# Low parts of 25 weight chunks of a decoder step: from negative copy and accumulating transfer to GpSimd subtraction

### Which function is being tuned?

```python
xn = rmsnorm(x, norm_mix)
proj = xn @ w_in                                     # 1024 -> 9216
a_b, a_c, a_x, b_val, b_glu, q, gate_logits = jnp.split(proj, cuts, axis=-1)
ya, new_a = causal_dwconv(buf_a, a_c * a_x, conv_a_w)          # width 3
ya = (a_b * ya) @ w_out_a
yb, new_b = causal_dwconv(buf_b, b_val * sigmoid(b_glu), conv_b_w)   # width 31
yb = silu(layernorm(yb + conv_b_bias, ln_b_g, ln_b_b)) @ w_out_b
yx = attention(q, mem_k, mem_v) @ w_out_x
g = sigmoid(gate_logits + b_gate).reshape(bsz, t, 3, D_MODEL)
h = x + (g[:, :, 0] * ya + g[:, :, 1] * yb + g[:, :, 2] * yx) @ w_o
h = h + (silu(rmsnorm(h) @ w_ff_gate) * (rmsnorm(h) @ w_ff_up)) @ w_ff_down
```

### What was edited?

`SUB` gets chunks 28 to 52: the cross-attention branch's gate and product (28 to 35), B of the first branch (36 to 39), that branch's gate and product (40 to 47), the second branch's gate (48 to 51) and the first chunk of its product (52). There GpSimd subtracts in two halves, each after the high half, and after the low products of the chunk two before; ScalarE's negative copy and GpSimd's transfer are gone there, and TensorE and the loads wait on the subtraction's semaphore.

```diff
--- before.py
+++ after.py
@@ -52,7 +52,7 @@
     0, 8, 16, 20, 28, 36, 40, 48, 52, 56, 60, 82, 94)
 
 
-SUB = (*range(C_B + 2), C_CX + 2, C_CX + 4)
+SUB = (*range(C_B + 2), C_CX + 2, C_CX + 4, *range(C_X, C_OB + 1))
 OWN = C_OB + 1
 
 
@@ -398,6 +398,15 @@
 
             return 2 * SUB.index(c) + 2
 
+        def last_use(c):
+
+            for first, use in ((C_OB, T["ob0"]), (C_A, T["a"]), (C_BA, T["ba"]), (C_X, T["x"])):
+                if C_GB <= c < C_OB:
+                    return T["gb"] + (2, 4, 7, 9)[c - C_GB]
+                if c >= first:
+                    return use + 2 * (c - first) + 1
+            return T["c1"] if c == C_CX else T[f"cx{c - C_CX}"] + 1
+
         def own(c):
 
             if isinstance(c, int):
@@ -539,7 +548,7 @@
                     if 2 <= c < C_B + 2:
                         pool.wait_ge(acc_done, T[f"kv{c - 2}"] + 1)
                     elif c >= C_B + 2:
-                        pool.wait_ge(acc_done, T["c1" if c == C_CX + 2 else f"cx{c - C_CX - 2}"] + (1 if c == C_CX + 2 else 2))
+                        pool.wait_ge(acc_done, last_use(c - 2) + 1)
                     for s in range(2):
                         ks = slice(s * HK, (s + 1) * HK)
                         pool.wait_ge(w_hi, 2 * c + s + 1)
@@ -578,13 +587,11 @@
                     done(last_use)
                     negative(slot)
 
-            def split_in_loop(i, per_body, c0, j, last_use):
+            def split_in_loop(i, per_body, c0, j):
 
                 act.wait_ge(w_loaded[j % 2], i * (8 * per_body) + 16 * ((c0 + j) // 2 + 1))
                 act.wait_ge(hi_used, i * per_body + (c0 + j - 1))
                 hi_part(j % 2)
-                done(last_use)
-                negative(j % 2)
 
 
             act.wait_ge(stats_clear, 1)
@@ -816,14 +823,14 @@
                 with act.Fori(0, 2) as i:
                     for p in range(2):
                         u0 = i * 8 + (t0 + 4 * p)
-                        split_in_loop(i, 4, c0, 2 * p + 1, u0 - 1)
+                        split_in_loop(i, 4, c0, 2 * p + 1)
                         for j in range(2):
                             done(u0 + j)
 
                             act.wait_ge(acc_read, u0)
                             nc.scalar.activation(two(sg[:, j, 2:SG]), halves(t0 + 4 * p + j), ACT.Sigmoid,
                                                  bias=param(i * 4 + (2 * p + j), row)).then_inc(sig, 1)
-                        split_in_loop(i, 4, c0, 2 * p + 2, u0 + 1)
+                        split_in_loop(i, 4, c0, 2 * p + 2)
 
             act.wait_ge(u_used, 1 + KT)
             gate_stage(T["x"], C_X, R_BG + BR_X, x_sig)
@@ -1779,15 +1786,17 @@
                                             start=start and k == 0 and xs is x[0], stop=False)
                 return last
 
-            def tile_lo(slot, j, use, x, k_at=0, ks=KT, stop=True, loaded=None, low_by_dma=False):
+            def tile_lo(slot, j, use, x, k_at=0, ks=KT, stop=True, loaded=None, low_by_pool=False):
 
 
                 out = acc[use % 4]
                 cols = slice(j * P, (j + 1) * P)
                 if isinstance(loaded, int) and loaded in SUB:
                     pe.wait_ge(w_sub, subtracted(loaded))
-                elif isinstance(loaded, int) and loaded < OWN or loaded is not None and low_by_dma:
+                elif isinstance(loaded, int) and loaded < OWN:
                     pe.wait_ge(w_rest[slot], turn(loaded) * 16)
+                elif loaded is not None and low_by_pool:
+                    pe.wait_ge(w_sub, loaded[0] * (2 * loaded[1]) + subtracted(loaded[2]))
                 elif loaded is not None:
                     pe.wait_ge(w_own, own(loaded))
                 for k in range(ks):
@@ -1826,7 +1835,7 @@
                 last.then_inc(hi_used, 1)
                 for j in range(2):
                     tile_lo(slot, j, static + j, x, loaded=None if j else c,
-                            low_by_dma=not isinstance(c, int) and c[2] < C_F).then_inc(acc_done, 1)
+                            low_by_pool=not isinstance(c, int) and c[2] < C_F).then_inc(acc_done, 1)
 
 
             pe.wait_ge(ident_made, 2)
```

### What does the profiler show before the change?

How to read it: one execution, slowest core, us unless ns; L and a number is a source line. 1 busy time by engine, 2 the same in 40 slices (tenths; PEclk the granted TensorE clock), 3 DMA queues, 4 the chain that set the end, 5 groups by cost and what they waited for, 6 DMA issues and landing times.

```text
span 1096.4 us, 21038 instructions
## 1 busy us (share of the span) xinstructions
PE 1085.4 (99%) x8989; PEld 1079.1 (98%) x8989; DVE 635.3 (58%) x1073; ACT 417.2 (38%) x499; POOL 95.0 (9%) x75
## 2 busy tenths in 40 slices
PE   9999999999999999999999999999999999999997
PEld 9999999999999999999999999999999999999997
DVE  6655677879888664685244664564454554422343
ACT  6643434543334544433447523342232322321221
POOL 3750000003200000000000000000000000000000
PEclk9999999999999999999999999999999999999999
DMA  9957876789887787678776723322323223232202
GB/s 301 286 184 179 212 205 155 223 207 293 248 236 166 188 199 193 159 150 219 172 193 171 239 85 113 116 78 82 109 77 115 77 77 114 87 106 90 94 30 78
DMA packets 129513, 172.86 MB, mean 158 GB/s; under 512 B 4086, under 2 KB 122190, under 8 KB 123926
## 3 DMA queue, kind: packets, MB, share of 16 engines
q1 hardware_dynamic: 98854, 106.99, 30.0%
q0 software_dynamic: 5904, 42.99, 19.6%
q10 hardware_dynamic: 24688, 21.90, 6.5%
HBM read 122.34 MB, written 7.54 MB: 118 GB/s over the span
## 4 chain that ended last, share of the span: by engine, by line
PE 95%; DVE 3%; ACT 1%; POOL 1%; issue 0%; DVEq 0%; ACTq 0%; POOLq 0%
PE acc L1777 57%; PE acc L1795 29%; PE acc L1877 2%; PE acc L1749 2%; PE acc L2119 1%; PE acc L1885 1%; PE acc L1983 1%; PE acc L1959 1%; PE acc L2115 1%; POOL w_l L546 1%; DVE o_acc L1356 0%; DVE ubyb L1191 0%; ACT junk_norm L610 0%; DVE yA L1411 0%; PE acc L2043 0%
## 5 line engine op out<-in xcount | busy, mean ns | idle before, releaser
L1777 PE MATMUL acc<-big_h,w_h 128*128 128x260 f32 x1960 | 397.1, 284 | 0.9 <-DVE ys_st L1652 0.6
L1777 PE MATMUL acc<-big_l,w_h 128*128 128x260 f32 x1960 | 394.2, 283 | 0.0
L1777 PEld LDWEIGHTS acc<-big_h,w_h 128*128 128x128 f32 x1960 | 301.4, 188 | 2.1 <-DVE ys_st L1652 1.1
L1777 PEld LDWEIGHTS acc<-big_l,w_h 128*128 128x128 f32 x1960 | 302.0, 189 | 0.0
L566 ACT ACTIVATE w_h<-w_raw 128x1024 fp32r<-128x1024 f32 x186 | 186.1, 1050 | 183.5 <-PE acc L1777 103.7
L1795 PE MATMUL acc<-big_h,w_l 128*128 128x260 f32 x1960 | 246.1, 283 | 0.0
L1795 PEld LDWEIGHTS acc<-big_h,w_l 128*128 128x128 f32 x1960 | 239.9, 189 | 0.1
L1191 DVE SCALAR_TENSOR_TENSOR ubyb<-ubyb,prm 128x512 f32<-128x512 f32 (+1 forms) x240 | 180.3, 751 | 15.1 <-DVE ubyb L1191 9.4
L1777 PE MATMUL acc<-hg_h,w_h 128*128 128x260 f32 x704 | 142.1, 283 | 0.0
L1777 PE MATMUL acc<-hg_l,w_h 128*128 128x260 f32 x704 | 141.6, 282 | 0.0
L1546 DVE TENSOR_TENSOR w_l<-w_raw,w_h 128x1024 fp32r<-128x1024 f32 x82 | 96.7, 1221 | 66.3 <-PE acc L1795 53.0
(11 more groups left out here) (238 smaller groups left out, 822.1 us busy)
## 6 DMA issues: line engine op xcount, KB each, us to landing
w_l<-w_raw POOLq DMA_DIRECT2D x41, 1024.0 KB, 8.2
w_raw<-in_w_in_dram SPq DMA_DIRECT2D x36, 1024.0 KB, 5.2
w_raw<-in_w_ff_gate_dram SPq DMA_DIRECT2D x11, 1024.0 KB, 5.3
w_raw<-in_w_ff_up_dram SPq DMA_DIRECT2D x11, 1024.0 KB, 5.3
k_st<-in_cache_mem_k_dram ACTq DMA_DIRECT2D x8, 1024.0 KB, 9.1
v_st<-in_cache_mem_v_dram ACTq DMA_DIRECT2D x8, 1024.0 KB, 12.1
w_raw<-in_w_ff_down_dram SPq DMA_DIRECT2D x8, 1024.0 KB, 4.9
w_raw<-in_w_v_dram SPq DMA_DIRECT2D x4, 1024.0 KB, 7.1
```

Source lines behind the costliest of these rows:

```text
L1777: last = M.matmul(out[:, b, 0:HALF], w_h[:, slot, k, cols], xs[:, k_at + k, b * HALF:(b + 1) * HALF], start=start and k == 0 and xs is x[0 ...
```

### What were the times without the change?

| | |
|---|---|
| time, median of 3 | 1099.06 us (1097.52 to 1099.21) |
| the profiled execution: time, span | 1098.13 us, 1096.4 us |
| PE (TensorE matmul) busy | 1085.4 us (99%) |
| DVE (VectorE) busy | 635.3 us (58%) |
| ACT (ScalarE) busy | 417.2 us (38%) |
| POOL (GpSimd) busy | 95.0 us (9%) |
| ACT copy w_l<-w_raw L569 | 41 x 1908 ns |
| POOL DMA issue w_l<-w_raw L550 | 41, 8.2 us from issue to landing |
| POOL subtraction w_l L546 | 22 x 2689 ns (half a chunk each) |

### What was expected?

TensorE was taken to bound the kernel where the change acts. Nothing saved, losses 12 + 5 + 8 + 3 = 28 us, less some 2 for overlap: 26 us slower, 1125 us, range 1106 to 1140, chance of slower 0.90.

### Did it help?

Run time went up by 2.9%.

| | before | after |
|---|---|---|
| time, median | 1098.76 us (1097.52 to 1099.21) | 1130.03 us (1128.44 to 1130.25) |
| span of the profiled execution | 1096.4 us | 1128.4 us |

The ratio after to before is 1.0286 (95% interval 1.0273 to 1.0298): 31 us slower. In the changed kernel most lines stand 7 to 9 further down: the convolution's tap is L1198 (L1191 before), GpSimd's subtraction L555 (L546), the high products L1784 (L1777).

The account below looks back on a forecast made before the run.

Parts of the forecast that it names:

- Nothing is saved: Chunks 28 to 52: the removed negative copy (1.9 us) and transfer (8.2 us) end no wait of TensorE, so saving 0.
- The two engines exclude each other: GpSimd's 50 added subtractions exclude VectorE: each chunk takes up to 4.8 us from VectorE's operations on two SBUF operands.
- A stall of about 12 us at the first product read of the cross-attention stage: Read at 351.81, little room: three chunks' subtractions (14.4 us) fall before it, a stall of about 12 us.
- 1.5 us in each of three later pairs, 5 in all: Later chunk pairs of the cross-attention stage: 14.9 us of taps and 9.6 of subtraction in 23 us, 5 us together.
- About 8 us at the first branch's first product read: Read at 490.35, which had waited only 1.56 us: two chunks' subtractions and earlier lag cost about 8 us.
- 3 us at the end of the layer norm's chain: Layer norm's chain before chunk 52: under 1 us to spare at its end, so about 3 us lost.
- the 2 us taken off for operations that overlap: Taken from the summed loss of 28 us: some 2 us less for overlapping operations, leaving 26 us.
- The rival: GpSimd's subtractions, with about 13 us of slack each, wait in VectorE's pauses; time stays 1099 us; chance within 0.2%: 0.08.

### Why the prediction came true, and which terms missed

The main cause of the 31.3 us: while GpSimd subtracts, VectorE's operations on SBUF operands stand still, and this makes VectorE late at three accumulator reads that TensorE waits for, 3.0 + 9.3 + 12.5 = 24.8 us; matmuls at TensorE's slow clock behind these waits make the other 7.4 us of 32.2 (the spans differ by 32.0). The number that shows it: with GpSimd subtracting one column of 256 in these chunks, all waits and their order kept, the kernel took 1097.84 us against 1098.13 before.

- *Nothing is saved.* Right. The change frees ScalarE of 45 us and the core of 25 transfers, and TensorE was waiting for neither. With 15 of the 25 chunks moved, where VectorE has room, the kernel took 1098.26 us, ratio 1.0002 (0.9993 to 1.0012).
- *The two engines exclude each other.* Right. A tap (one step of VectorE's convolution) of 0.75 us took 2.62 when it met a subtraction, and 1.50 when the subtraction was half as long. The sum charged a chunk's full 4.8 us to VectorE, though; a meeting of a tap and a subtraction cost 1.9 to 2.0, so 3.8 to 4.0 a chunk. The Trainium skill (SBUF — State Buffer, section "SBUF: two separate sides") says that GpSimd and VectorE hold one port pair in turn, each for a whole instruction, and that VectorE needs it for two SBUF inputs. The trace agrees: in the changed kernel the three product reads that fell into a subtraction (at 547.34, 570.44 and 593.51) took 0.70 us each, as elsewhere, while the additions of two SBUF operands right behind them took about 2.26 instead of 0.70.
- *A stall of about 12 us at the first product read of the cross-attention stage.* The size was right: 3.0 + 9.3 us of waiting. Its composition was not as put, and that the sizes met is partly luck: it comes in two waits, the first already at the gate's first chunk, and four chunks' subtractions stand in front of the read instead of three, 8 x 2.0 us instead of 14.4. The fourth gets there because the read is already late. (Three chunks' 14.4 us less the room of 0.7 us between the read and the next gate chunk would have been 13.7, not 12.) With chunks 28 to 31 moved alone the kernel took 1115.04 us, 16.9 more than before.
- *1.5 us in each of three later pairs, 5 in all.* The stall was forecast because 14.9 us of taps and 9.6 of subtraction do not fit into the 23 us of two chunks. Wrong: no wait there. The term that was too large is the price of a meeting. Before the first of these reads no tap met a subtraction at all, and VectorE waited 8.7 us for TensorE. Between the last two (414.80 and 437.89, 23.09 apart) VectorE has no pause: four meetings of 1.87 us are 7.5, and taps and reads are 15.6, together 23.1 us against TensorE's 23.0. It fits by a hair, and what VectorE falls behind, 0.1 us, is within its room.
- *About 8 us at the first branch's first product read.* The place was right, the size too small: 12.5 us. From 497.9 three chunks' subtractions, not two, fall in front of it (six meetings, 12.0 us), the third again because the read is already late, and some 2.4 us of lag come from before. The forecast named that lag but gave it nothing: two chunks' 9.6 us less the 1.56 us that the read had waited are already the 8. With chunks 38 to 43 moved alone the kernel took 1112.72 us, 14.6 more.
- *3 us at the end of the layer norm's chain.* Wrong: no wait. Chunk 52's subtraction does meet the chain, and makes two operations 2.90 us long instead of 0.75. But ScalarE, rid of its negative copy of 1.9 us there, takes the square root sooner, so the chain starts 1.9 us earlier against TensorE (622.1 instead of 591.9 + 32.1 = 624.0), and a pause of 2.4 us that the chain had before its last operations takes up the rest. It is the one place found where the removed work gave VectorE time back.
- *The slow clock was left out of the sum.* It is 7.4 us more of matmul time (2.5, 2.35 and 2.1 us of it are seen in the 64 products behind each of the three waits): around the second of them the granted clock is 0.70 on the mean while TensorE waits and 0.80 in the 11.7 us of full work behind. The Trainium skill (TensorE: Matmul & The Clock Gate, "What's actually happening") says that a clock gate halves TensorE's rate when it is idle until activity releases it; the trace agrees with 64 products in 10.01 us instead of 7.66 right after a wait. With 15 chunks moved and no wait the clock stayed at 1.00, so it is the wait that lowers it and not GpSimd's work.

So 26 us of loss were forecast and 31.3 came. That these are near is in part luck: two terms came to nothing (5 and 3), two were missed or too small (7.4 of clock, 4.5 at the second stall), and the 2 us taken off for operations that overlap were not saved. The direction, the mechanism and the two places were read from the trace; the single sizes were only half right.

The rival, that GpSimd would slip its subtractions into VectorE's pauses, fails at the tight reads, since before the change VectorE already worked for 22.9 us ahead of the one and 22.5 us ahead of the other without a pause over 0.3 us, and between two taps that depend on each other GpSimd gets its turn at once.

### What carries over to other kernels?

Before moving work from one engine to GpSimd, look at what VectorE does meanwhile: a GpSimd subtraction on SBUF operands added nearly its own length to a VectorE operation on two SBUF operands (1.87 of 2.4 us, 0.75 of 1.27). Other GpSimd instructions were not tried. Count this against VectorE's room before each result that the bounding engine waits for, not against VectorE's busy share (58% here). Where VectorE has that room the move is free; so keep the old way for the chunks just ahead of the tight reads, or put VectorE's deferrable work behind the read and see what it delays there (with 8 taps moved behind the first tight read its wait of 9.3 us was gone, and waits of 3.1 and 1.2 us came up later). And add to each stall of TensorE the slow clock behind it, here 2.5, 2.35 and 2.1 us behind waits of 3.0, 9.3 and 12.5: about the same for a short wait as for a long one.

### What did the runs show of the hardware?

- The engines do not always take turns. VectorE sums 14 terms into two accumulating sums in turn, so an operation does not need the one just before it, and they overlap: 0.48 us each, 5.63 us for all 14. GpSimd's first subtraction stood still until that run was over: it began at 322.09, VectorE's run ended at 324.7, and both halves took 7.36 us instead of 4.8; VectorE's next addition then took 2.50 us. In a chain of taps that wait for each other, with pauses below 0.2 us between them, GpSimd got in after one tap. That the overlap is what kept GpSimd out is a reading of these two cases; no run varied it alone.
- The single-input operation that begins a convolution tile, from SBUF to SBUF, stood still too: 2.50 us at 504.24 instead of 0.55, and 1.58 us (at 344.75) in the kernel with half of the columns subtracted.
- A stall can lengthen itself: during TensorE's wait a further chunk's low part is made, and this takes from VectorE the very time that it needs to end the wait. Here that was about 4 us of each long stall.
